# Retention states of the samples: where their stream runs, and its matmuls in array tiles

**Trace summary.** One profiled execution on the slowest core, in us unless ns is written; L12 is line 12 of the kernel. 1 busy time (PEld: TensorE's weight loads), 2 busy tenths in 40 slices (PEclk: granted clock), 3 DMA queues, 4 the chain that ended last, 5 costly groups with the idle time before them and its releaser, 6 DMA issues.

```text
span 1668.8 us, 32601 instructions; the slowest of 8 cores (1657.7 to 1668.8 us)
## 1 busy us (share of the span) xinstructions
PE 1620.6 (97%) x10945; PEld 1038.4 (62%) x10945; DVE 868.1 (52%) x1651; ACT 669.9 (40%) x1165; POOL 542.3 (32%) x830
## 2 busy tenths in 40 slices
PE   6999999999999999999999999999999999999997
PEld 5666666555565665666665665665655656666666
DVE  4622222855655663889283354448556566422225
ACT  4621022354433554544373544555543345310123
POOL 3000001557747631222140210025677475000002
PEclk9999999999999999999999999999999999999999
DMA  6634434243235466686678987976443241543422
GB/s 156 157 52 85 83 67 82 52 77 64 39 64 102 77 160 176 181 217 158 159 196 209 242 215 213 246 199 190 77 102 59 58 100 27 114 76 56 91 46 103
DMA packets 55745, 201.31 MB, mean 121 GB/s; under 512 B 6688, under 2 KB 21024, under 8 KB 45840
## 3 DMA queue, kind: packets, MB, share of 16 engines
q0 software_dynamic: 15840, 103.82, 35.4%
q1 hardware_dynamic: 39600, 95.07, 16.5%
q10 hardware_dynamic: 144, 0.35, 0.1%
HBM read 256.69 MB, written 47.25 MB: 182 GB/s over the span
## 4 chain that ended last, share of the span: by engine, by line
PE 87%; DMA 5%; issue 2%; ACT 2%; POOL 2%; DVE 2%; DVEq 0%; POOLq 0%; ACTq 0%; SPq 0%
PE pb L713 78%; PE po L713 4%; DMA U<-sret 3%; PE psU L713 2%; PE sx L713 2%; PE sx L717 1%; DMA hB<-xT 1%; DMA nrs<-U 1%; ACT rstd L733 0%; POOL hC L722 0%; DMA cf_sb<-cf 0%; DVE xn L725 0%; POOL aff L722 0%; POOL stt L722 0%; ACT L733 0%
## 5 line engine op out<-in xcount | busy, mean ns | idle before, releaser
L713 PE MATMUL pb<-xn,wring 128*128 128x352 bf16 (+3 forms) x5856 | 936.3, 308 | 12.0 <-ACT sg L733 7.0
L713 PEld LDWEIGHTS pb<-xn,wring 128*128 128x128 bf16 x5856 | 564.5, 98 | 308.0 <-issue 19.1
L713 PE MATMUL pb<-hC,wring 128*128 128x352 bf16 (+4 forms) x2576 | 425.4, 307 | 1.2 <-DVE hB L722 1.2
L722 DVE TENSOR_TENSOR hC<-pb,sg 128x352 bf16<-128x352 f32 (+3 forms) x270 | 136.5, 508 | 373.0 <-PE pb L713 346.9
L713 PEld LDWEIGHTS pb<-hC,wring 128*128 128x128 bf16 x2576 | 249.6, 98 | 124.3 <-issue 2.0
L733 ACT ACTIVATE sg<-pb 128x352 bf16<-128x352 f32 (+3 forms) x270 | 120.4, 451 | 461.7 <-PE pb L713 452.2
L713 PE MATMUL pb<-wring,xn 128*128 128x512 bf16 (+1 forms) x544 | 163.2, 379 | 0.0
L157 POOL DMA_DIRECT2D wring<-w_gu x44 | 24.5, 556 | 418.0 <-PE pb L713 389.0
L722 DVE TENSOR_TENSOR hB<-pb,hB 128x352 f32<-128x352 f32 (+4 forms) x152 | 73.8, 495 | 95.0 <-PE pb L713 94.0
L725 DVE SCALAR_TENSOR_TENSOR U<-psU,ksf,U 128x512 f32<-128x512 f32 x128 | 94.9, 747 | 21.3 <-DMA U<-sret 9.1
L722 DVE TENSOR_TENSOR hA<-pb,hA 128x352 f32<-128x352 f32 (+1 forms) x144 | 72.7, 513 | 63.9 <-PE pb L713 63.2
(11 more groups left out here) (147 smaller groups left out, 1703.4 us busy)
## 6 DMA issues: line engine op xcount, KB each, us to landing
wring<-w_gu POOLq DMA_DIRECT2D x44, 1024.0 KB, 10.2
U<-sret SPq DMA_DIRECT2D x64, 512.0 KB, 5.9
nrs<-U SPq DMA_DIRECT2D x64, 512.0 KB, 5.5
wring<-w_in POOLq DMA_DIRECT2D x24, 1024.0 KB, 9.7
wring<-w_d POOLq DMA_DIRECT2D x16, 768.0 KB, 7.8
wring<-w_d POOLq DMA_DIRECT2D x16, 640.0 KB, 10.4
wring<-w_out POOLq DMA_DIRECT2D x8, 1024.0 KB, 10.6
hA<-xT SPq DMA_DIRECT2D x2, 1408.0 KB, 13.9
```

What stands on the lines that cost most here:

```text
L713: return P.op('pe', lambda h: h.matmul(out, lhsT=lhsT, rhs=rhs, start=start, stop=stop), reads=reads, writes=writes, cost=passes * max(_fr ...
L722: return P.op(eng, lambda h: h.tensor_tensor(out=out, in0=a, in1=b, op=op), reads=reads, writes=writes, cost=cost)
```

**Old kernel.**

| what | before |
| --- | --- |
| median of the timed runs | 1672.44 us |
| fastest of the timed runs | 1668.44 us |
| profiled execution, its own time | 1670.36 us |
| its span, slowest core | 1668.8 us |
| TensorE matmul, busy | 1620.6 us (97%) |
| VectorE, busy | 868.1 us (52%) |
| ScalarE, busy | 669.9 us (40%) |
| GpSimd, busy | 542.3 us (32%) |
| chain that ended last, on TensorE | 87% |
| chain, loads of states (U<-sret) | 3% |

**Reference program.**

```python
def ret_chunk(q, k, v, s0, log_g):
    # S_t = gamma * S_{t-1} + k_t^T v_t ;  o_t = q_t S_t
    ...
    return o, s_new
...
    # per-head GroupNorm (per token), affine over all value channels
    on = ((of - mu) * lax.rsqrt(var + EPS)).reshape(b, t, RET_HEADS * RET_VDIM)
    on = (on * gn_w + gn_b).astype(xn.dtype)
    return (jax.nn.silu(g) * on) @ w_out, s
```

**Modification.** Three things are changed.

- Place: four states (of head 0) are handled beside the last head of R0, in the first four parts of the tile hC instead of U. The other 60 are one stream that is paced over F01, F10 and the first projections of R1, and drained there.
- Spreading: two samples at a time, by two matmuls with 32 rows (partitions 0 to 31 and 32 to 63; the values of the samples are copied to the second 32 partitions for this), each with a broadcast column of the identity as its weights. `sel` is gone.
- Outputs: four samples at a time, by matmuls whose weights are 32 columns wide, each sample of the four in its own 32 partitions of `po`; there are four tiles `snb` instead of two. The statistics and the gate read the outputs from the four groups of partitions.

```diff
--- before.py
+++ after.py
@@ -545,8 +545,7 @@
         cs = SB("cs_sb", [128, 2, NA], F32)
         cf = SB("cf_sb", [128, NCF], F32)
         U = SB("U", [128, 4, 1024], F32)
-        snb = [SB("snb%d" % i, [128, 2, 512], BF16) for i in range(2)]
-        sel = SB("sel", [128, 16, 128], BF16)
+        snb = [SB("snb%d" % i, [128, 2, 512], BF16) for i in range(4)]
         ksf = SB("ksf", [128, 4, 2, 16], F32)
         vx = [SB("vx%d" % i, [128, 512], BF16) for i in range(4)]
         kdx = SB("kdx", [128, 256], BF16)
@@ -1160,7 +1159,6 @@
                     norm_soon(T, wcol, b, c0, n, tag)
             return after
 
-
         def uv(slot, off, n):
             return U[:, slot, off:off + n], [('U', slot, g) for g in range(off // 64, (off + n + 63) // 64)]
 
@@ -1195,19 +1193,127 @@
                 [pok, sk], [onk], 777)
             return on, onk
 
-        def gn_gate(on, onk, n, h, gap, gk):
+        def gn_gate(on, onk, n, h, gap, gk, rows=False):
+
             pg, pgk = SX.take()
             pv = pg[:].bitcast(BF16)[:, 0:512].rearrange("p (e n) -> p e n", e=4)
             for e4 in range(4):
                 tr(pv[:, e4, 0:n], on[0:n, e4 * 128:(e4 + 1) * 128], identb[0:n, 0:n], [onk, 'identb'], [pgk])
             gw = cf[:, C_GNW + h * 4:C_GNW + h * 4 + 4].unsqueeze(2).to_broadcast([128, 4, n])
             gb = cf[:, C_GNB + h * 4:C_GNB + h * 4 + 4].unsqueeze(2).to_broadcast([128, 4, n])
-            tt('dve', aff[:, :, 0:n], pv[:, :, 0:n], gw, ALU.mult, [pgk, 'cf'], ['aff'])
+            if rows:
+                n = 16
+                gb = cf[:, C_GNB + h * 4:C_GNB + h * 4 + 4].unsqueeze(2).to_broadcast([128, 4, n])
+                gw = cf[:, C_GNW + h * 4:C_GNW + h * 4 + 4].unsqueeze(2).to_broadcast([128, 4, 4])
+                for i in range(4):
+                    src = pv.rearrange("p e (j r) -> p e j r", r=32)[:, :, :, i]
+                    tt('dve', aff[:, :, 4 * i:4 * i + 4], src, gw, ALU.mult, [pgk, 'cf'], ['aff'])
+            else:
+                tt('dve', aff[:, :, 0:n], pv[:, :, 0:n], gw, ALU.mult, [pgk, 'cf'], ['aff'])
             SX.free()
             tt('pool', aff[:, :, 0:n], aff[:, :, 0:n], gb, ALU.add, ['aff', 'cf'], ['aff'])
             tt('pool', gap, aff[:, :, 0:n], gap, ALU.mult, ['aff'] + gk, gk)
 
-        def ret_layer(half, T, tag, out_lo, out_hi, after):
+
+        def sample_steps(h, first):
+            steps = []
+            def s_at(u):
+                if u < 4:
+                    return C.f(u, 0, 1024), C.fk(u, 0, 1024), u + 4
+                return uv(u % 4, 0, 1024) + (u % 4,)
+
+            def s_load(u):
+                hh, bb = u // 16, u % 16
+                if u < 64:
+                    t, k, i = s_at(u)
+                    P.dma('sp', [(t, sret[bb, hh])], writes=k, semkey=('sld', i))
+
+            def begin():
+                d16 = cf[:, C_D16:C_D16 + 256].rearrange("p (a b) -> p a b", a=16)
+                for c in range(2):
+                    qv = qm[:, c, 0:256].rearrange("p (a b) -> p a b", a=16)
+                    tt('dve', qv, qsf[:, h, c, :].unsqueeze(2).to_broadcast([128, 16, 16]), d16, ALU.mult,
+                       [('qsf', h), 'cf'], ['qm'])
+                if first:
+                    s_load(16 * h)
+                    s_load(16 * h + 1)
+
+            def pair_a(b):
+                def go():
+                    for i in range(2):
+                        if (h, b) != (0, 2):
+                            s_load(16 * h + b + 2 + i)
+
+                    def spread(e):
+                        ins = None
+                        for i in range(2):
+                            p = slice(32 * i, 32 * i + 32)
+                            ins = e.matmul(psU[:, i, :], lhsT=identb[p, 32 * i + b + i:32 * i + b + i + 1].to_broadcast([32, 128]),
+                                           rhs=vx[h][p, :], start=True, stop=True)
+                        return ins
+                    P.op('pe', spread, reads=['identb', ('vx', h)], writes=PU, cost=290)
+                    for i in range(2):
+                        t, k, _ = s_at(16 * h + b + i)
+                        tv = t.rearrange("p (c e) -> p c e", c=2)
+                        for c in range(2):
+                            stt(tv[:, c, :], psU[:, i, :], ksf[:, h, c, b + i:b + i + 1], tv[:, c, :], ALU.mult, ALU.add,
+                                [('psU', i), ('ksf', h)] + k, k)
+                return go
+
+            def unit_b(b):
+                def go():
+                    u = 16 * h + b
+                    t, k, i = s_at(u)
+                    tv = t.rearrange("p (c e) -> p c e", c=2)
+                    acopy(snb[b % 4][:], tv, k, [('snb', b % 4)])
+                    aact(t, t, ACT.Copy, k, k, scale=gam[h])
+                    P.dma('sp', [(nrs[b, h], t)], reads=k, semkey=('sst', i), is_out=True)
+                return go
+
+            box = {}
+
+            def four_o(b):
+                def go():
+                    if b == 0:
+                        box['po'] = PO.take()
+                    if (h, b) == (0, 0):
+                        s_load(4)
+                        s_load(5)
+                    po, pok = box['po']
+
+                    def dots(e):
+                        ins = None
+                        for c in range(2):
+                            for j in range(4):
+                                w0 = 17 * (b + j) - b // 4
+                                ins = e.matmul(po[32 * j:32 * j + 32, :], lhsT=qm[:, c, w0:w0 + 32], rhs=snb[j][:, c, :],
+                                               start=b == 0 and c == 0, stop=b == 12 and c == 1)
+                        return ins
+                    P.op('pe', dots, reads=['qm'] + [('snb', j) for j in range(4)], writes=[pok], cost=650)
+                return go
+
+            def fin_a():
+                po, pok = box['po']
+                box['s'] = gn_stats(po, pok, 128)
+
+            def fin_b():
+                po, pok = box['po']
+                box['on'] = gn_on(po, pok, 128, *box['s'])
+                PO.free()
+
+            def fin_c():
+                on, onk = box['on']
+                gn_gate(on, onk, 128, h, gS[:, h, :, :], [('gS', h)], True)
+
+            steps.append(begin)
+            for b in range(0, 16, 2):
+                steps.extend([pair_a(b), unit_b(b), unit_b(b + 1)])
+                if b % 4 == 2:
+                    steps.append(four_o(b - 2))
+            steps.extend([fin_a, fin_b, fin_c])
+            return steps
+
+        def ret_layer(half, T, tag, out_lo, out_hi, after, beside=None):
             RO = (B, A)[half]
             off = 32 if half == 0 else 0
             qk_hi = NA if half == 0 else NB
@@ -1286,6 +1392,8 @@
                     else:
                         o, ok = vx[h], [('vx', h)]
                     acopy(o[0:n, :], pb[0:n, :], [pk], ok)
+                    if t == 8:
+                        acopy(o[n:2 * n, :], pb[0:n, :], [pk], ok)
                     bank.free()
                 S.main(8 * 512, go)
 
@@ -1510,13 +1618,18 @@
                 wrel(wg[2])
 
             main_qkv(0)
+            if half == 1:
+                S.finish(beside)
             gcost = 32 * sum(n for (_, _, n) in qbl)
             ocost = 32 * sum(n for (_, _, n) in obl)
             vcost = 32 * sum(n for (_, _, n) in qbl) + 8 * 8 * 512
             for h in range(4):
                 span = gcost + (2 * ocost if h == 2 else 0) + (vcost if h < 3 else 0)
                 strm = S.add(chunk_steps(h), 0.97 * span if h < 3 else 2.2 * span)
+                side = S.add(beside, 2.2 * span) if h == 3 and half == 0 else None
                 main_g(h)
+                if side:
+                    S.finish(side)
                 if h < 3:
                     main_qkv(h + 1)
                 S.finish(strm)
@@ -1525,83 +1638,6 @@
                 out_block(2, wo, b)
             wrel(wo[0][2])
             wrel(wo[1][2])
-
-
-        def sample_steps(h, first):
...
-                    t, k = uv(u % 4, 0, 1024)
...
-            def unit_a(b):
...
-                    t, k = uv(u % 4, 0, 1024)
...
-                    mm(pv, sel[:, b, :], vx[h][:, :], True, True, ['sel', ('vx', h)], [pvk])
...
-                    t, k = uv(u % 4, 0, 1024)
...
-            def unit_o(b):
...
-                    mm(po[:, :], qm[:, c, 16 * b:16 * b + 128], snb[b % 2][:, c, :], b == 0 and c == 0, b == 15 and c == 1,
-                       ['qm', ('snb', b % 2)], [pok])
...
 
 
         for h in range(4):
@@ -1644,9 +1680,9 @@
         wrel(wprec)
 
         ffn(A, 0, NA, 'F00', norm_after(A, C_NM1, 'R0', accA), n_outer=3, first=(HB,))
-        tt('pool', sel[:], identb[:, 0:16].unsqueeze(2).to_broadcast([128, 16, 128]),
-           identb[:, 0:16].unsqueeze(2).to_broadcast([128, 16, 128]), ALU.mult, ['identb'], ['sel'])
-        ret_layer(0, A, 'R0', 32, NA, norm_after(A, C_NF1, 'F01'))
+        sw = [x for h in range(4) for x in sample_steps(h, h == 0)]
```

(24 more changed lines are left out.)

**Predicted.** TensorE, busy 97% of the span and taking instructions in order, was taken as the bound. From about 1670 us, 19 for tiles and 8 for the move came off and 3 went on: 1646, predicted as 1645 us, range 1627 to 1663.

**Effect.**

| what | before | after |
| --- | --- | --- |
| median of the timed runs, same chip | 1669.07 us | 1658.61 us |
| profiled execution, its own time | 1670.36 us | 1657.78 us |
| span of the slowest core | 1668.8 us | 1656.2 us |

What follows compares the result with a forecast made beforehand.

Steps and rivals of the forecast that it cites:

- first term: Samples' matmuls on TensorE: about 41 us falls to about 14 side by side, less some 8 for shape changes: 19 saved.
- The allowance of 8 us for the changes of tile shape: On TensorE, some 8 us, an estimate, taken off 27 saved, for filling and draining the array at 48 shape changes.
- This time arrives at the end: Whole kernel: the 19 us saved on TensorE's path were taken in full off about 1670 us.
- The move gives 8 us back in F10: Spreading the states' traffic cuts it by about a sixth; about 8 of 10 us of F10's idle and clock loss return.
- The move costs 3 us at its ends: Some 3 us lost: stream beside half B's loads at F01's start, and R1's chunk steps waiting for U's last stores.
- The other side: Tiles not parallel or emptied at shape changes, saving none of 27 us, and late stream delaying R1: 1676 us.
- the third part of it: In R1, the late stream holds up the chunk steps by more than the DMA gives back.

**Why the prediction was right in its first term and too low in the sum.**

The kernel after takes 1658.61 us against 1669.07, ratio 0.9926; the prediction was 1645 us (1627 to 1663), as 1670 - 19 - 8 + 3. The time lies inside because the range is 36 us wide: the gain is half of the 25 us that were forecast, or less. **The main cause of the measured gain is that the samples' matmuls take 18.5 us less of TensorE's queue. With the tiles alone about half of that turns into waits; with the move as well TensorE idles little more than before, and the saving arrives. The slowest core, which sets the time, got less of it than the mean of the cores, because a reshuffled opening drew the cores apart.**

- *Matmuls in array tiles save 19 us of the queue.* Right, in mechanism and size. Two spreads start 3 ns apart and the next work 0.32 us after the first; eight output matmuls take 0.55 us. Taken over all cores, the samples' matmuls cost 42.1 us before and 19.1 after. At each of the 48 groups the last matmul ahead of it also holds the queue for 0.24 us instead of 0.15, another 4.5: 42.1 - 19.1 - 4.5 = 18.5 us. The allowance of 8 us for the changes of tile shape, an estimate without a row behind it, was close: 0.1 us ahead of each group and 0.1 us behind it, about 10 us in all. The Trainium skill (TensorEngine Tiling (Array Packing), Key Properties) says that different tiles work in parallel and that a change of the tiling mode drains the engine; the trace agrees with the first, with 3 ns between starts, and the 0.2 us for a group's two changes fit the second.

- *This time arrives at the end.* For the most part only with the other half. With the tiles and the grouping, in the old place, the kernel took 0.9948 of the time (0.9922 to 0.9973), about 8 us less: TensorE's idle time behind the opening (the stages' medians added up) rose from 22.4 to 32.0 us and took the rest. In the changed kernel it is 23.7 us. The longest kind of wait with the tiles alone, 7.9 us in F10, stood behind Silus: in one place ScalarE put three states and two table loads between two Silus, and TensorE stood for 4.9 us without a PSUM bank. In the changed kernel 0.5 us of these waits are left. The Trainium skill (ScalarE: Activation LUTs, What ACT_TABLE_LOAD costs) gives about 1.28 us for the table load itself; the trace agrees, 1.28 us.

- *The move gives 8 us back in F10, because weights and states compete for the same transfers and the move thins the traffic.* The amount holds for the move alone. With the place and the grouping changed and the matmuls on the whole array the kernel took 0.9953 of the time (0.9932 to 0.9973), and F10 up to its last Silu fell from 221.5 to 211.5 us, with idle time down from 7.4 to 0.6. The first half of the reason holds for the larger part of the waits: of the 7.4 us that TensorE waits in F10 before, 4.5 end with VectorE at the update of a state whose load had just landed (means over the cores). These loads took 20 to 25 us, against a median of 6.8, and while the slowest one of the profiled core was under way the DMA engines were busy throughout (share 1.03). With the move alone 0.3 us of such waits are left. The second half falls: the traffic in F10 (870 to 1120 us) hardly thinned, from 224 GB/s to 222 with the move alone and 216 with both changes. In the changed kernel the DMA engines are 93 and 98% busy from 960 to 1080 us, more than before, and TensorE idles for 0.4 us of these 120 in the profiled core. So busy DMA engines cost time where an update stood waiting for its load, and next to none in these 120 us, in which they were busier. With the tiles alone, when the stores beside F10 wrote a sixteenth of their bytes in an unchanged order, the DMA share in F10 fell from 0.87 to 0.69 and F10 stayed (217.7 and 218.8 us): its waits behind Silus don't come from transfers, and its waits behind loads, 4.2 us, lie in a stretch that the shorter stores left as dense as it was. In the kernel with both changes F10's idle time is 4.9 us, nearly all of it again behind loads, so the move brought less there than alone. What in the move shortened these waits, the pace of the stream or the new order of the rest, wasn't tried.

- *The move costs 3 us at its ends.* About right. The stretch from the end of F10 into R1, where the stream now ends, took 328.4 us instead of 325.1, with 2.8 us more idle time, and F01 idles for 2.1 us more; R0 with its four states got shorter by 2.4. The reason named for R1, that its steps must wait for the last stores of U, isn't shown: in the profiled core no engine's wait there is put down to a store.

- *What the sum left out.* The opening (the pooling ahead of the first feed-forward block), which the diff doesn't touch, grew from 72.3 to 78.0 us. The order of all instructions is searched anew for each program, and the new order let TensorE stand for 6.3 us in the profiled core: its next work needed a bank that ScalarE had to empty, and ScalarE stood at a square of a block of x that hadn't landed. With the opening's old order put back, and all else as changed, the opening took 72.4 us and the kernel 1654.55 us, ratio 0.9894 (0.9877 to 0.9910). That is a gain of 1.06% instead of 0.74%. It comes from the slowest core: by the medians of the timed runs the mean of the cores is 1665.6 us before, 1647.2 after (in another set of runs) and 1646.9 with the old opening, the slowest core 1670.8, 1657.1 and 1653.0. Most of what the opening lost wasn't lost to the mean core, since with the old opening the stages behind it are longer by 4.7 us; why they are, with their order unchanged, stays open.

- *The other side.* It was that tiles don't run side by side or that each change of shape empties the array so far that nothing is saved. The 3 ns between starts rule out the first and the 18.5 us the second. The late stream holding up R1, the third part of it, cost 3.3 us there, less than the move gave back.

What stays open: the move and the tiles were each run with the groups of the change, and each in one order of the instructions, so the split between them is less sure than its intervals. With the opening as before the kernel is 17.8 us faster, where the forecast was 25. The terms as measured come to -18.5 for the tiles, some -4 in F10's waits and clock, +3 at the ends and +5.7 in the opening, about -14; the stages of the median core come to -15.6, and the time follows the slowest core, which fell by 12.6 in the profiled spans.

**What to carry to other kernels.**

When a scheduler orders the whole program anew after each edit, a change is measured together with a reshuffle of all it doesn't touch: cut both traces into stages, look first at those that the diff leaves alone, and hold their order fixed before the edit is judged. Small matmuls that stand in the way of a TensorE-bound stage are worth packing into tiles, at about 0.2 us for each group's change of shape and back, so in groups as large as the data allow. A busy DMA beside a wait is neither proof nor excuse: look at what stands ahead of the releasing instruction on its own engine, and whether that one waited for a load. If bytes are taken away as a test, see first that they go in the stretch where that load is under way.

**What the runs showed of the hardware.**

- Eight matmuls of 512 columns, four tiles of 32 columns wide twice in a row, took 0.55 us from start to next start, against 8 x 0.216 = 1.73 us at the distance that single ones of the same width have in the kernel before. Their weight loads, 92 to 98 ns each, didn't show as gaps between them.
- The granted clock fell to 0.5 in the opening around a wait of TensorE of 6.29 us (34 to 40.6 us in the kernel after), and likewise behind one of only 1.13 us (40.6 to 47 us with the old opening). Eight matmuls of 352 columns behind these waits lasted 2.51 us in the kernel after and 2.50 us in the kernel before.
- A load of one state, 512 KB, took 23.3 us to land while the DMA engines were busy throughout (share 1.03), and 6.8 us in the median of the 32 loads issued from 870 to 1120 us in the same core; TensorE stood for 3.6 us at its end.
- Cutting the stores of 32 states to a sixteenth of their bytes brought the traffic in F10 from 220 to 165 GB/s and changed TensorE's waits behind Silu by nothing that the trace shows (7.9 us both times).
